# Streaming-encoder block on eight cores: the first two time tiles share sixteen weight units of the first gate and up stage

**Profile.** How to read it: one execution, slowest core, us unless ns; L and a number is a source line. 1 busy time by engine, 2 the same in 40 slices (tenths; PEclk the granted TensorE clock), 3 DMA queues, 4 the chain that set the end, 5 groups by cost and what they waited for, 6 DMA issues and landing times.

```text
span 2316.5 us, 36691 instructions; the slowest of 8 cores (2312.8 to 2316.5 us)
## 1 busy us (share of the span) xinstructions
PE 2282.2 (99%) x12889; PEld 1081.9 (47%) x12889; DVE 1027.8 (44%) x1456; ACT 797.4 (34%) x1257; POOL 333.3 (14%) x632
## 2 busy tenths in 40 slices
PE   6999999999999999999999999999999999999998
PEld 2444544444445444454445544455444544445444
DVE  5532562551347523475235742357323573234523
ACT  2323452521245212452125521255213551115412
POOL 1111111111111111111111111111111111111110
PEclk9999999999999999999999999999999999999999
DMA  9999989789996899969998699995999869998497
GB/s 187 181 178 172 181 135 148 128 169 175 169 158 122 178 172 171 152 121 184 173 170 148 120 185 173 171 148 112 194 173 170 145 110 184 170 152 139 84 169 160
DMA packets 100111, 366.63 MB, mean 158 GB/s; under 512 B 11232, under 2 KB 14432, under 8 KB 98912
## 3 DMA queue, kind: packets, MB, share of 16 engines
q0 software_dynamic: 90432, 328.31, 85.7%
q1 hardware_dynamic: 8016, 33.86, 4.3%
q10 hardware_dynamic: 1488, 2.12, 0.3%
HBM read 666.30 MB, written 17.83 MB: 295 GB/s over the span
## 4 chain that ended last, share of the span: by engine, by line
PE 93%; DMA 3%; DVE 1%; ACT 1%; issue 1%; DVEq 0%; ACTq 0%; POOL 0%; POOLq 0%
PE ps L1012 25%; PE ps L1121 25%; PE ps L1017 25%; PE ps L1162 4%; DMA wr<-w 3%; PE ps L1215 2%; PE ps L1173 2%; PE ps L1053 2%; PE ps L1075 1%; PE ps L1234 1%; PE ps L1262 1%; PE ps L1244 1%; PE ps L1265 1%; PE ps L1091 1%; PE ps L1150 1%
## 5 line engine op out<-in xcount | busy, mean ns | idle before, releaser
L1012 PE MATMUL ps<-hT,wr 128*128 128x512 bf16 x2816 | 668.4, 380 | 20.5 <-DMA wr<-w 20.5
L1017 PE MATMUL ps<-hT,wr 128*128 128x512 bf16 x2816 | 665.2, 379 | 0.0
L1121 PE MATMUL ps<-hid,wr 128*128 128x512 bf16 x2794 | 617.4, 379 | 0.0
L398 POOL DMA_DIRECT2D wr<-w x609 | 322.8, 531 | 1858.4 <-PE ps L1017 1015.1
L735 DVE TENSOR_TENSOR hid<-sg,ps 128x512 bf16<-128x512 f32 x330 | 226.6, 687 | 764.1 <-PE ps L1017 721.3
L459 ACT ACTIVATE sg<-ps 128x512 f32<-128x512 f32 x330 | 195.4, 596 | 809.7 <-PE ps L1012 806.6
L1012 PEld LDWEIGHTS ps<-hT,wr 128*128 128x128 bf16 x2816 | 276.0, 98 | 354.5 <-issue 25.0
L1017 PEld LDWEIGHTS ps<-hT,wr 128*128 128x128 bf16 x2816 | 275.6, 98 | 332.8 <-issue 0.8
L1121 PEld LDWEIGHTS ps<-hid,wr 128*128 128x128 bf16 x2794 | 268.0, 98 | 319.9 <-issue 0.3
L425 ACT ACTIVATE sqr<-xres 128x512 f32<-128x512 f32 x216 | 134.8, 627 | 271.8 <-DVE xres L746 242.9
L746 DVE SCALAR_TENSOR_TENSOR xres<-ps,xres 128x512 f32<-128x512 f32 x127 | 87.3, 688 | 239.8 <-PE ps L1121 239.8
(11 more groups left out here) (93 smaller groups left out, 1225.4 us busy)
## 6 DMA issues: line engine op xcount, KB each, us to landing
wr<-w POOLq DMA_DIRECT2D x609, 512.0 KB, 11.9
y<-xres SPq DMA_DIRECT2D x30, 512.0 KB, 14.6
xres<-x SPq DMA_DIRECT2D x7, 2048.0 KB, 15.3
wr<-pool_out POOLq DMA_DIRECT2D x16, 512.0 KB, 3.5
xres<-x SPq DMA_DIRECT2D x2, 512.0 KB, 9.2
xres<-x ACTq DMA_DIRECT2D x2, 512.0 KB, 12.1
etab<-biasT SPq DMA_DIRECT2D x1, 1024.0 KB, 14.4
pool_out<-V SPq DMA_DIRECT2D x2, 512.0 KB, 24.5
```

Of the source, the lines that this page charges most:

```text
L398: e.dma_start(out=wr[:, u % NW, :], in_=w_h[source(u)]).then_inc(s_w[u % NW], 16)
L1012: ins = e.matmul(bank[b], lhsT=w[:, c, :], rhs=h[:, c, :], start=(c == 0), stop=(c == NDC - 1))
L1017: ins = e.matmul(bank[b + 1], lhsT=w[:, NDC + c, :], rhs=h[:, c, :], start=(c == 0), stop=(c == NDC - 1))
L1121: ins = e.matmul(bank[6 + d % 2], lhsT=blocks(unit_at["dn", i, f, t // 16])[:, t % 16, :], rhs=hid[:, fc, :], start=(fc == 0), stop=(fc == ...
```

**Starting point.**

- median of 3 runs: 2320.08 us (2319.29 to 2610.5)
- profiled execution: 2318.06 us, span of its slowest core (4) 2316.5 us
- spans of the 8 cores: 2312.8 to 2316.5 us
- TensorE (PE) busy: 2282.2 us, 99%
- VectorE (DVE) / ScalarE (ACT) busy: 1027.8 / 797.4 us
- weight loads: 609 of 512 KB, median 11.9 us from issue to landing
- DMA: 366.63 MB at 158 GB/s, engines 90% or more busy in most of the first slices

**Task.**

```python
def swiglu_ffn(x, w_gate, w_up, w_down):
    return (jax.nn.silu(x @ w_gate) * (x @ w_up)) @ w_down
...
        x = x + 0.5 * swiglu_ffn(rmsnorm(x, ffn1_norm[l]), ...)
        x = x + hybrid_mixer(rmsnorm(x, mix_norm[l]), w_in[l], ...)
        x = x + 0.5 * swiglu_ffn(rmsnorm(x, ffn2_norm[l]), ...)
        x = rmsnorm(x, final_norm[l])
```

**Change tried.** The list `first_items` holds the 44 items of gu of tiles 0 and 1 in a new order: six of tile 0; then tile 0's items 6 to 15 alternating with tile 1's items 0 to 9; tile 1's 10 to 15; tile 0's 16 to 21 (38 items so far, JOINT); and tile 1's 16 to 21, which stay behind down stage 0. For chunks 0 to 15 both tiles use one load of the unit, so 16 loads fall away (609 become 593) and a slot is free only after tile 1's item. To allow this: tile 1 is now treated as tile 0 is (unscaled `hT`, three VectorE operations per item); tile 0's `hid` lies in `PT`, `expS` and `kT`, tile 1's in `hid`; tile 1's x is loaded in four pairs of chunks after items 0 to 3; the constants are loaded after item 14; the exponentials of `etab` move to the projection of tile 0; and `gained` of the mixer norm of tile 0 is done within four of the last six items.

```diff
+    LAG, SHARED = 6, 16
+    first_items = [(0, j) for j in range(LAG)]
+    for j in range(LAG, SHARED):
+        first_items += [(0, j), (1, j - LAG)]
+    first_items += [(1, j) for j in range(SHARED - LAG, SHARED)]
+    first_items += [(0, j) for j in range(SHARED, NFC)]
+    JOINT = len(first_items)
+    first_items += [(1, j) for j in range(SHARED, NFC)]
...
+        if (kind, i, f) == ("gu", 1, 0):
+            ks = range(SHARED, NFC)
...
+    for j in range(SHARED):
+        unit_at["gu", 1, 0, j] = unit_at["gu", 0, 0, j]
...
+            if kind == "gu" and (i, f) in ((0, 0), (1, 0)):
+                return p_up, place[1 if k < SHARED else i, k] + 1
...
-            e.wait_ge(s_x0[3], 16)
-            e.wait_ge(p_up, 7)
-            load_x(1)
-            e.wait_ge(p_up, 16)
+            for k in range(4):
+                e.wait_ge(s_x0[k], 16)
+                e.wait_ge(p_up, k + 1)
+                load_pair(1, k)
+            e.wait_ge(p_up, place[1, 4])
+            e.dma_start(out=poolw_in, in_=poolw_h[:, :]).then_inc(s_pw, 16)
...
+            def first_gates(lo, hi):
+                e.activation(out=scrap[:, 0:1], in_=epsc[:, 0:1], func=AF.Silu)
+                for n in range(lo, hi):
+                    if n == place[1, 0]:
+                        root(1, 0)
+                        e.activation(out=scrap[:, 0:1], in_=epsc[:, 0:1], func=AF.Silu)
...
+                    if 2 <= n < 6:
+                        e.wait_ge(s_x0[n - 2], 32)
+                        for q in (2 * n - 4, 2 * n - 3):
+                            square(1, 0, q)
...
                 rinv_qk(7)
                 if i == 0:
+                    e.wait_ge(s_const, 48)
+                    e.wait_ge(v_set, 4)
+                    for h in range(8):
+                        v = etab[:, h].rearrange("p g q -> p (g q)")
+                        e.activation(out=v, in_=v, func=AF.Exp, bias=far[:, h:h + 1]).then_inc(a_etab, 1)
...
+                    e.tensor_tensor(out=hid_row(i, 0, j), in0=sg[:, n % 3, :], in1=up, op=ALU.mult).then_inc(v_hid, 1)
+                    if 2 <= n < 6:
+                        unscaled(1, n - 2)
+                    if 3 <= n < 7:
+                        for q in (2 * n - 6, 2 * n - 5):
+                            if q > 0:
+                                added(1, 0, q)
+                    if JOINT < n < JOINT + 5:
+                        for q in (2 * (n - JOINT) - 2, 2 * (n - JOINT) - 1):
+                            gained(0, 1, q)
...
-            gate_up(0, 0, {0: (0, 0), 21: (1, 0)}, none)
+            first_gate_up(0, JOINT, {0: (0, 0), place[1, 0]: (1, 0)}, none)
             down(0, 0, -1, 0, 8, None, (), ((a_rl, root_of(1, 0)),))
-            gate_up(1, 0, {0: (0, 1)}, (((a_fold, 8),), ((a_fold, 6),), ((a_fold, 4),)))
+            first_gate_up(JOINT, 2 * NFC, {JOINT: (0, 1)}, (((a_fold, 6),), ((a_fold, 4),), ((a_fold, 8),)))
```

More of the change, by code:

```diff
@@ L449, in gate @@
                     n = F * NFC + j
[L450 to L462, removed]
+                    e.wait_ge(p_gate, n + 1)
+                    e.wait_ge(v_hid, n - 2)
+                    e.activation(out=sg[:, n % 3, :], in_=bank[GATE_BANKS[j % 3]], func=AF.Silu).then_inc(a_silu, 1)
+                    if following < NT and 11 <= j < 11 + NDC:
+                        if j == 11:
                             x_loaded(e, following)
-                        square(following, 0, j - at)
+                        square(following, 0, j - 11)
             def project(i, first, early):
@@ L623, in _ @@
             root(0, 0)
-            gate(0, 0, 1)
-            root(1, 0)
-            e.wait_ge(s_const, 48)
-            e.wait_ge(v_set, 4)
-            for h in range(8):
-                v = etab[:, h].rearrange("p g q -> p (g q)")
-                e.activation(out=v, in_=v, func=AF.Exp, bias=far[:, h:h + 1]).then_inc(a_etab, 1)
+            first_gates(0, JOINT)
             down(0, 0, -1, 1, 0, 8)
             root(0, 1)
-            gate(1, 0, NT)
+            first_gates(JOINT, 2 * NFC)
             project(0, None, None)
@@ L936, in _ @@
                                 scalar2=None, op0=ALU.mult).then_inc(v_poolw, 1)
-            down(0, 0, -1, 1, 0, 8, (1, 0))
-            hidden(1, 0, (0, 1), NT)
+            down(0, 0, -1, 1, 0, 8, None)
+            e.memset(PT[0:64, 4].rearrange("p h (b t) -> p (h b) t", t=128)[:, :, 64:128], 0.0).then_inc(v_set, 1)
+            e.wait_ge(s_const, 48)
+            e.tensor_scalar(out=far[:], in0=far[:], scalar1=-1.0, scalar2=None, op0=ALU.mult).then_inc(v_set, 1)
+            first_hidden(JOINT, 2 * NFC)
             project(0, None)
@@ L986, in summed, with first_gate_up @@
                 e.matmul(bank[sum_bank(i, n)], lhsT=ones, rhs=accb[:, n % 2, :], start=True, stop=True).then_inc(p_sum, 1)
+            def first_gate_up(lo, hi, hooks, free):
+                for n in range(lo, hi):
+                    i, j = first_items[n]
+                    u = unit_at["gu", i, 0, j]
+                    w = blocks(u)
+                    b = first_bank(n)
+                    H = chunks_gained(i, 0)
+                    if n >= 3:
+                        e.wait_ge(a_silu, n - 2)
+                        e.wait_ge(v_hid, n - 2)
+                    for of, value in free[n - lo] if n < lo + 3 else ():
+                        e.wait_ge(of, value)
+                    if n > 0:
+                        loaded(e, u)
+                    else:
+                        e.wait_ge(s_w0, 16)
+                    for c in range(NDC):
+                        if j == 0:
+                            e.wait_ge(v_h, H + c + 1)
+                        ins = e.matmul(bank[b], lhsT=w[:, c, :], rhs=hT[:, i, c, :], start=(c == 0), stop=(c == NDC - 1))
+                    ins.then_inc(p_gate, 1)
+                    if n == 0:
+                        loaded(e, u)
+                    for c in range(NDC):
+                        ins = e.matmul(bank[b + 1], lhsT=w[:, NDC + c, :], rhs=hT[:, i, c, :], start=(c == 0),
+                                       stop=(c == NDC - 1))
+                    ins.then_inc(p_up, 1)
+                    if n in hooks:
+                        summed(*hooks[n])
             def gate_up(i, f, hooks, free):
```

95 lines of the change are left out of this document (54 added, 41 removed).

**Outcome.** New time over old: 1.0036, so close to no change.

The changed kernel takes 2328.15 us (median of 9 runs, before 2319.29, also 9): ratio 1.0036, 95% interval [1.0023, 1.0048], 8.4 us slower. That is no change by 2%, and inside the range; but it is more than twice the + 3.2 us of the sum. Now and then an execution of an eight-core program is disturbed by some per cent on one die; the differences and ratios here are made without those. The profiled execution took 2328.03 us, and its slowest core is core 0 (before it was core 4).

A forecast was written before the change was run, and what follows sets the result against it. TensorE, busy 99% of the span, was taken to bound the kernel. Gone 6.2, added 5.5 + 0.3 + 0.2 + 2.1 + 1.3 = 9.4, net + 3.2 us: forecast 2322 us, range 2314 to 2332 us.

The forecast's parts named there:

- + 3.2 us of the sum: Whole kernel: 6.2 us gone against 9.4 us added, net + 3.2 us on the profiled execution.
- case A: The forecast itself: x costs before unit 5 what it cost before unit 10, plus two new waits; 2318 to 2327 us, chance 0.60.
- Gone, 6.2: Tile 0, before item 10: the weight stall, wait plus 1.5 us of half clock, goes; 6.2 us won.
- Early loads of x, 5.5: Items 0 to 5: x delays unit 5, in three waits of 1 to 2 us before items 3, 4, 5; 5.5 us.
- VectorE at the sum, 0.2 with a bound of 1.0: Sum behind item 7: VectorE's lag from items 3 to 5, mostly covered by weight waits; 0.2 us, nothing to 1.0.
- The shared stretch, 0.3 for all: From item 7: slot to landing takes 5.95 to 6.65 us of 6.9, at most one hit by the constants; 0.3 us in all.
- the bound given for a hit: Shared stretch: loads meeting other traffic take 7.4 to 9.6 us, costing 1.3 to 3.6 us for each unit hit.
- rival C: Shared stretch: loads landing 6.4 us or more after issue make each of eight pay the excess; slower, chance 0.12.
- Projection, 2.1: Start of tile 0's projection: TensorE waits for ScalarE's square, behind late gained and table loads; 2.1 us, bounds 0.8 and 3.
- Down stage 1, 1.3: Start of down stage 1: the moved exponentials delay the first copy of the values; TensorE waits 1.3 us, bounds 0.5 and 2.

The follow-up runs named there:

- x_absent: Changed kernel without tile 1's x loads in the shared start (tile 0's x read instead, x loaded some 20 items later); + 3.2 us against before, ratio 1.0029.
- const_late: Changed kernel with the load of the constants moved from item 14 to item 27; + 6.7 us against the kernel before, ratio 1.0029.
- ln_ahead: Changed kernel with one short Ln on ScalarE ahead of the root of tile 0's mixer norm; + 5.2 us against the kernel before, ratio 1.0036.
- etab_early: Changed kernel with the eight exponentials of etab put back ahead of down stage 0; + 3.8 us against the kernel before, ratio 1.0016.
- early_share: Changed kernel with lag 4, x issued earlier, squares summed by TensorE, scaling on ScalarE, constants late, exponentials and Ln table early; + 7.9 us against before, ratio 1.0031.
- x_halves: Changed kernel with tile 1's x in two loads of 1024 KB, after items 0 and 2, instead of four; + 7.8 us against before, ratio 1.0033.

**Why the prediction was right and where it was wrong.**

The time lies inside the range, but a microsecond above the 2327 us at which case A ends, and the 8.4 us are more than twice the forecast's 3.2. It fell into the range because that goes on to 2332, and not because the working held: two terms were far too small, and the largest came in part at another place.

- **Gone, 6.2: right for the core that had it.** No 4.5 us stand before item 10 on any core. The seven other cores had waited 1.94 us at most there. On them other waits went, in down stage 0, which the prediction had costed at nothing.
- **Early loads of x, 5.5: right in size, half in place.** x_absent puts it at 5.0 us up to the sum. But only 3.6 of it on core 0 was lost ahead of item 7 (in waits before items 4 and 5, not 3 to 5; the cores have one to three such waits, 1.5 to 5.1 us together), and the rest as lateness of VectorE. Item 7 began at 45.2 us, not at 47 to 48. The sentence that failed is that nearly all 5.7 us fall ahead of unit 5. x had 36% of the engines, not "about half", so it was in flight until 45.7 us, and what it took from the weights was spread over items 1 to 7.
- **VectorE at the sum, 0.2 with a bound of 1.0: this step failed.** It measured 2.9 on core 0 (0.6 to 2.94 over the cores), and 1.6 more where the half clock followed. The rate was right (4.5 forecast, 4.36 measured). What was made of it was not. Three items a microsecond late each are 3 us by the prediction's own figures, and the bound of 1.0 isn't worked out from them; x_absent shows 2.07. And the waits for weights were to cover this lag. They can't, because VectorE stands in order behind each landing of x: while TensorE waits for weights, VectorE waits for the same traffic. The half clock was left out on the ground of the earlier trace rows; it followed 2.93 us of waiting here on core 0 and not on core 5.
- **The shared stretch, 0.3 for all: too small.** 3.1 us on core 0. The part that a run settles is the constants: at most one hit by them had been allowed, and it came. `etab` was issued at 79.9 us, unit 12 at 82.9, and it took 8.2 us. That lies within the bound given for a hit (7.4 to 9.6 us), but 0.3 was taken and not the bound. Units 8 to 15 took 5.0 to 6.9 us on core 0 but for that one, so rival C's condition, 6.4 us for each, was not met; but two more passed it, 6.8 and 6.9 us, and each cost a wait of 0.62 us. With the constants out of the way three loads of that stretch took 4.9 to 5.4 us (const_late, core 0). An estimate by the Trainium skill, DMA: Bandwidth & Descriptors (Anatomy of one DMA), was 3.2 us for a load: the trace disagrees, and the measurement decides.
- **Projection, 2.1: right, measured 2.1** (0.54 + 0.29 + 1.28), and ln_ahead shows that the table load is 1.0 of it. With the 2.66 us that the Trainium skill, ScalarE: Activation LUTs (What ACT_TABLE_LOAD costs), counts per change, the term would have been 4.9 us, an estimate; this trace does not bear that out.
- **Down stage 1, 1.3: right,** measured 1.29 to 1.50, and shown by etab_early to be the exponentials alone.
- **The sum.** Against the two mis-sized terms, 0.2 and 0.3, stand 5.2 (item 7 with the sum, and item 8) and 3.1 us. Against the early term of 5.5 stand 3.6. (5.2 - 0.2) + (3.1 - 0.3) - (5.5 - 3.6) = 5.9, near the 5.2 by which 8.4 exceeds 3.2.

Still open: why some loads of the shared stretch took 6.8 us without the constants, how the last 1.14 us of the projection divide, and why the kernel before is 3.7 us slower on one of the three chips, which no trace here explains.

**What to carry to other kernels.**

A load brought forward takes its bandwidth from whatever was tight at the new place, and each engine that reads it in order inherits its lateness; so ask for every such engine what stands behind the first instruction that needs the data, not only whether TensorE waits for it. Where one late transfer holds up two engines, the wait of the one gives the other no time to catch up. When a burst of small loads is costed as "at most one hit", the sum should carry the hit; and a moved operation also moves the function table that ScalarE holds, for better or worse.

**What had not been expected of the hardware.**

- An earlier issue did not mean an earlier landing, and larger pieces came with one: in early_share the last pair of x (512 KB) landed 21 us after its issue, at 46 us, while two queues were sharing full engines. With x in two loads of 1024 KB the last landed at 40.9 us. From 21 to 41 us the queue of x moved 1.69 MB in packets of 3.7 KB (early_share) and 2.10 MB in packets of 7.3 KB (x_halves), beside a queue of weights that took 71 and 68% of the engines. In packets of 14.5 KB, in the kernel before at 46 us, it had 47.3% of the engines.
- In the first stage, a wait of 2.93 us was followed by half clock (1.2 GHz: 3.49 us for eight matmuls) on core 0, and not on core 5, where they took 1.89 us. On core 3 it followed a wait for weights of 2.56 us (3.33 us for eight). In x_absent eight waits of 2.06 or 2.07 us were followed by it on three cores of eight.
- ScalarE's table load waits with its instruction: after the wait for the sum it came at 52.40 us, where ScalarE had been idle for 2.90 us:

```profile
52.40 1.28 ACT L471 ACT_TABLE_LOAD   x1 [2.90 <-PE ps L1042]
```

A small operation of the same function ahead of the wait (ln_ahead) takes the load off the path.
